# Trailing sums of the pooling group: shifted matmuls on TensorE, or a running-sum scan on VectorE

### What is the reference?

```python
POOL_WINDOWS = (2, 4, 8, 16)

def multiscale_pool(p, w_pool, scale):
    B, S, _ = p.shape
    pf = p.astype(jnp.float32)
    cs = jnp.cumsum(pf, axis=1)
    count = jnp.arange(1, S + 1, dtype=jnp.float32)[:, None]
    outs = []
    for gi, win in enumerate(POOL_WINDOWS):
        lo, hi = gi * POOL_GROUP_DIM, (gi + 1) * POOL_GROUP_DIM
        c = cs[..., lo:hi]
        lagged = jnp.pad(c[:, :S - win], ((0, 0), (win, 0), (0, 0)))
        mean = (c - lagged) / jnp.minimum(count, float(win))
        outs.append(mean - pf[..., lo:hi])
    d = jnp.stack(outs, axis=2)
    y = jnp.einsum('bsgc,gcd->bsgd', d, w_pool.astype(jnp.float32)).reshape(B, S, D_POOL)
    return (y * scale.astype(jnp.float32)).astype(p.dtype)
```

### Which lines change?

The weights are no longer scaled. VectorE forms the trailing sum of each group by a scan over PB and PB shifted by the window (add the one, subtract the other), with the last column carried to the next segment in WSC. One further pass scales the sum and subtracts the token, into DF. TensorE then has one matmul a group. In segment 0 the first columns are divided by the true count.

```diff
@@ buffers
-        DFB = sb("DFB", [128, 16], BF16)
-        WPA = sb("WPA", [128, 4, 128], BF16)
-        WPB = sb("WPB", [128, 4, 128], BF16)
+        WS = sb("WS", [128, 512], F32)
+        WSC = sb("WSC", [128, 4], F32)
+        DF = [sb(f"DF{i}", [128, 512], BF16)[:, :] for i in range(2)]
@@ TensorE, pool
                     for p in range(4):
-                        win = 2 ** (p + 1)
-                        c0 = win - 1 if s == 0 else 0
                         bu = B.nb()
                         ps = bank(bu, act_yp, g * 4 + p + 1)
-                        q.wait_ge(act_pb, g * 4 + p + 1)
-                        if s:
-                            q.wait_ge(dve_pb_head, l * 12 + (s - 1) * 4 + p + 1)
-                        e.matmul(ps[:, c0:512], lhsT=WPA[:, p, :], rhs=PB[:, p, 16 + c0:528], start=True, stop=False)
-                        for j in range(1, win):
-                            ins = e.matmul(ps[:, c0:512], lhsT=WPB[:, p, :], rhs=PB[:, p, 16 + c0 - j:528 - j], start=False, stop=j == win - 1)
-                        if s == 0:
-                            q.wait_ge(dve_first, (l * 4 + p) * 3 + 3)
-                            ins = e.matmul(ps[:, 0:c0], lhsT=WPC[:, p, :], rhs=DFB[:, 0:c0], start=True, stop=True)
-                        ins.then_inc(full[bu[0]], 1)
+                        q.wait_ge(dve_df, g * 4 + p + 1)
+                        e.matmul(ps[:, :], lhsT=WPC[:, p, :], rhs=DF[p % 2], start=True, stop=True).then_inc(full[bu[0]], 1)
@@ ScalarE, pool
                         q.wait_ge(dve_phalo, l * 12 + (s - 1) * 4 + p + 1 if s else l * 12)
+                        if g:
+                            q.wait_ge(dve_df, (g - 1) * 4 + p + 1)
                         e.activation(out=PB[:, p, 16:528], in_=ps[:, :], func=AF.Identity).then_inc(act_pb, 1)
@@ VectorE, pool
                     for p in range(4):
                         B.nb()
+                        if g:
+                            q.wait_ge(dve_df, (g - 1) * 4 + p + 1)
+                        if s == 0:
+                            e.memset(PB[:, p, 0:16], 0.0).then_inc(dve_pb_head, 1)
                         if s:
                             q.wait_ge(dve_phalo, l * 12 + (s - 1) * 4 + p + 1)
                             e.tensor_copy(out=PB[:, p, 0:16], in_=PHALO[:, p, :]).then_inc(dve_pb_head, 1)
                         if s < 3:
                             q.wait_ge(act_pb, g * 4 + p + 1)
-                            q.wait_ge(dve_pb_head, l * 12 + s * 4 - 4 + p + 1 if s else l * 12)
+                            q.wait_ge(dve_pb_head, g * 4 + p + 1)
                             e.tensor_copy(out=PHALO[:, p, :], in_=PB[:, p, 512:528]).then_inc(dve_phalo, 1)
                     outs = [B.nb() for _ in range(4)]
-                    if s == 0:
-                        for p in range(4):
...
+                    for p in range(4):
+                        win = 2 ** (p + 1)
+                        n = g * 4 + p
+                        q.wait_ge(act_pb, n + 1)
+                        q.wait_ge(dve_pb_head, n + 1)
+                        q.wait_ge(dve_df, n)
+                        q.wait_ge(dve_ws, 2 * n)
+                        e.tensor_tensor_scan(out=WS[:, :], data0=PB[:, p, 16:528], data1=PB[:, p, 16 - win:528 - win],
+                                             initial=0.0 if s == 0 else WSC[:, p:p + 1], op0=ALU.add, op1=ALU.subtract).then_inc(dve_ws, 1)
+                        q.wait_ge(dve_ws, 2 * n + 1)
+                        e.tensor_copy(out=WSC[:, p:p + 1], in_=WS[:, 511:512]).then_inc(dve_ws, 1)
+                        if p >= 2:
+                            bank(outs[p - 2])
+                        elif g:
+                            q.wait_ge(act_yp, (g - 1) * 4 + p + 3)
+                        c0 = win - 1 if s == 0 else 0
+                        if c0:
...
+                        e.scalar_tensor_tensor(out=DF[p % 2][:, c0:512], in0=WS[:, c0:512], scalar=1.0 / win, in1=PB[:, p, 16 + c0:528],
+                                               op0=ALU.mult, op1=ALU.subtract).then_inc(dve_df, 1)
```

More of the change, by code:

```diff
@@ L216, in build @@
         dve_first = sem("dve_first")
+        dve_ws = sem("dve_ws")
+        dve_df = sem("dve_df")
         act_yp = sem("act_yp")
@@ L942, in dve_program @@
                         q.wait_ge(wp_landed, 16 * (l + 1))
-                        for p in range(4):
-                            win = 2 ** (p + 1)
-                            e.tensor_scalar(out=WPA[:, p, :], in0=WPF[:, p, :], scalar1=1.0 / win - 1.0, scalar2=None, op0=ALU.mult)
-                            e.tensor_scalar(out=WPB[:, p, :], in0=WPF[:, p, :], scalar1=1.0 / win, scalar2=None, op0=ALU.mult)
                         e.tensor_copy(out=WPC[:, :, :], in_=WPF[:, :, :]).then_inc(dve_wp, 1)
@@ new lines, in dve_program @@
+                    for p in range(4):
[15 more added lines that the diff above has]
+                        if c0:
+                            m = l * 4 + p
+                            q.wait_ge(dve_first, 2 * m)
+                            e.tensor_tensor(out=CS[:, 0:c0], in0=WS[:, 0:c0], in1=INVC[:, 0:c0], op=ALU.mult).then_inc(dve_first, 1)
+                            q.wait_ge(dve_first, 2 * m + 1)
+                            e.tensor_tensor(out=DF[p % 2][:, 0:c0], in0=CS[:, 0:c0], in1=PB[:, p, 16:16 + c0], op=ALU.subtract).then_inc(dve_first, 1)
+                        e.scalar_tensor_tensor(out=DF[p % 2][:, c0:512], in0=WS[:, c0:512], scalar=1.0 / win, in1=PB[:, p, 16 + c0:528],
+                                               op0=ALU.mult, op1=ALU.subtract).then_inc(dve_df, 1)
```

### What does the profiler show before the change?

The page is one execution under the profiler, slowest core; times in us unless marked ns, Lnnn a source line. Parts: engine busy times, 40 slices in busy tenths (PEclk is TensorE's granted clock), DMA queues, the critical chain, the costliest instruction groups (busy, mean ns, idle before and its releaser), DMA issues.

```text
span 4248.9 us, 49892 instructions; the slowest of 8 cores (4229.9 to 4248.9 us)
## 1 busy us (share of the span) xinstructions
PE 3353.7 (79%) x16067; PEld 1532.1 (36%) x16067; DVE 1717.8 (40%) x3880; ACT 1619.8 (38%) x2687; POOL 155.4 (4%) x205
## 2 busy tenths in 40 slices
PE   5667779998766669999767666999975676799993
PEld 3333334443222334444323233444422332344442
DVE  3434343334454344333544443433345434433345
ACT  3344541113653444112455534211255445321135
POOL 0000000000000000000000000000000000000000
PEclk8778889999877789999878777999987787899996
DMA  6435412223323342222324334122233343222201
GB/s 136 57 50 70 60 30 40 40 40 40 53 41 50 53 67 40 39 33 35 47 40 63 46 52 67 24 40 40 40 43 50 50 69 47 45 40 40 40 1 79
DMA packets 179504, 206.32 MB, mean 49 GB/s; under 512 B 8344, under 2 KB 158648, under 8 KB 179256
## 3 DMA queue, kind: packets, MB, share of 16 engines
q0 software_dynamic: 170816, 184.63, 30.8%
q1 hardware_dynamic: 8440, 18.50, 1.2%
HBM read 379.08 MB, written 8.65 MB: 91 GB/s over the span
## 4 chain that ended last, share of the span: by engine, by line
PE 68%; ACT 14%; DVE 8%; issue 5%; DMA 3%; DVEq 0%; ACTq 0%; POOL 0%; SPq 0%; POOLq 0%
PE PS L641 21%; PE PS L652 21%; PE PS L463 8%; PE PS L614 6%; PE PS L517 3%; ACT XB L803 3%; ACT XF L805 2%; PE PS L547 2%; ACT RB L789 2%; ACT HN L771 2%; PE PS L559 2%; DMA ARENA<-x 1%; DMA GW<-w_in 1%; ACT RSQ L790 1%; DVE SM L1020 1%
## 5 line engine op out<-in xcount | busy, mean ns | idle before, releaser
L652 PE MATMUL PS<-ARENA,RG 128*128 128x512 bf16 x4096 | 887.3, 379 | 0.0
L641 PE MATMUL PS<-XB,RG 128*128 128x512 bf16 x4096 | 886.6, 379 | 0.3
L810 ACT ACTIVATE HR<-PS 128x512 bf16<-128x512 f32 x512 | 302.8, 596 | 1176.3 <-PE PS L641 1165.9
L641 PEld LDWEIGHTS PS<-XB,RG 128*128 128x128 bf16 x4096 | 400.7, 98 | 483.5 <-issue 1.4
L652 PEld LDWEIGHTS PS<-ARENA,RG 128*128 128x128 bf16 x4096 | 400.7, 98 | 482.7 <-issue 0.2
L1092 DVE TENSOR_TENSOR XF<-XF,PS 128x512 f32<-128x512 f32 x512 | 322.9, 682 | 497.7 <-PE PS L652 497.7
L463 PE MATMUL PS<-XB,RG 128*128 128x512 bf16 x2048 | 515.8, 408 | 0.0
L1082 DVE TENSOR_TENSOR ARENA<-HR 128x512 bf16<-128x512 bf16 x512 | 217.3, 425 | 604.6 <-ACT HR L810 603.2
L517 PE MATMUL PS<-ARENA,DG 128*128 128x512 bf16 x512 | 154.3, 431 | 207.2 <-DVE ARENA L912 103.8
L463 PEld LDWEIGHTS PS<-XB,RG 128*128 128x128 bf16 x2048 | 209.3, 104 | 278.2 <-issue 76.4
L803 ACT ACTIVATE XB<-XF,PRMT 128x512 bf16<-128x512 f32 x256 | 205.3, 802 | 231.2 <-DVE XF L1076 230.8
(11 more groups left out here) (150 smaller groups left out, 2916.4 us busy)
## 6 DMA issues: line engine op xcount, KB each, us to landing
RG<-w_in POOLq DMA_DIRECT2D x80, 1024.0 KB, 10.9
RG<-w_ff POOLq DMA_DIRECT2D x64, 1024.0 KB, 13.4
RG<-w_out POOLq DMA_DIRECT2D x32, 1024.0 KB, 10.4
ARENA<-x SPq DMA_DIRECT2D x16, 512.0 KB, 5.8
y<-ARENA SPq DMA_DIRECT2D x16, 512.0 KB, 2.7
WPF<-w_pool SPq DMA_DIRECT2D x4, 256.0 KB, 2.8
gscr<-G SPq DMA_DIRECT2D x16, 16.0 KB
GI<-gscr SPq DMA_DIRECT2D x16, 8.0 KB, 1.5
```

The lines of the kernel that those rows point to most:

```text
L641: ins = e.matmul(ps[:, :], lhsT=W1[j // 4][:, k, (j % 4) * 128:(j % 4 + 1) * 128], rhs=XB[:, k, tb * SEG:(tb + 1) * SEG], start=k == 0, st ...
L652: ins = e.matmul(ps[:, :], lhsT=W2[j // 4][:, j % 4, m * 128:(m + 1) * 128], rhs=H[:, j, tb * SEG:(tb + 1) * SEG], start=j == 0, stop=j == 7)
L810: e.activation(out=HR[j % 2][:, :], in_=ps[:, :], func=AF.Relu).then_inc(act_hr, 1)
```

### How long did it take before?

| | value |
|---|---|
| three timed runs | 4249.73, 4504.0, 4523.3 us (median 4504.0) |
| the profiled execution's own time | 4249.97 us |
| its span, slowest core (8 cores: 4229.9 to 4248.9) | 4248.9 us |
| TensorE matmuls busy | 3353.7 us, 79% |
| VectorE busy | 1717.8 us, 40% |
| ScalarE busy | 1619.8 us, 38% |
| shifted matmuls (L545, L547) | x480, median 379 ns |
| mean granted clock of TensorE | 0.878 of full |
| TensorE in the chain that ended last | 68% |

### What did the forecast say?

TensorE was taken to set the pooling phase's pace before, and to wait for VectorE's serial rounds after; 46 - 6 + 28 = +68 us on the profiled 4250 us gave 4318 us, range 4270 to 4375.

### Did it help?

New time over old: 1.0178, so slower.

The changed kernel takes 1.0178 times as long as the kernel before, 95% interval 1.0134 to 1.0222; its profiled execution took 4327.64 us (span 4326.5 us) against 4249.97 us. The four timed executions of the changed kernel were 4323.16, 4327.64, 4612.09 and 4785.63 us; in the last two the cores of one die or of both show a lower granted clock (0.75 to 0.83 against 0.86), and they lift the median to 4469.86 us, so all comparisons here use the undisturbed ones.

What follows compares the result with a forecast made beforehand.

Steps and rivals of the forecast that it cites:

- The mechanism: Pooling phase: TensorE, in-order, waits for VectorE's four serial rounds before its last matmul; value matmuls start 3.8 us later.
- The step that failed: Pooling, VectorE: rounds of 2.1 us each; in segment 3 they start behind the first projection and hide, gaining 6 us.
- The term in the sum for segments 0 to 2: Twelve pooling phases with halo saves before the first scan: value matmuls 3.8 us later each, 46 us in all.
- the strongest way to no slowdown: VectorE's scan takes one ordinary pass, 0.69 us; round 1.6 us, clock hardly falls, about 4260 us; no separate chance given.
- The 1.5 us a phase: Segment 3 pooling: no halo saved, rounds hide behind projections; four phases gain some 1.5 us each, 6 us.
- The fallen clock: Value matmuls behind TensorE's 9 us wait: half clock for about 4 us loses 2 us a phase, 24 to 32 us.
- The three terms: Sum over pooling and value phases: 46 us for late value matmuls, minus 6 for segment 3, plus 28 for clock.

### Why was the prediction right or wrong?

The forecast was 4318 us, 68 more than before; the executions compared took 4323 to 4328 us, the profiled one 77 more than before. The mechanism held. The step that failed is the size of VectorE's rounds (scan, carry copy, scaling pass) against what should cover them: they were put at 2.1 us and took 2.36 us, and they did not hide behind the projections of 1.73 us in segment 3, where a gain of 6 us was forecast and 6.6 us were lost. The term in the sum for segments 0 to 2 was 4 us too small for the same reason.

- TensorE would wait for VectorE in its in-order queue, and the wait would be worth more than the 26 matmuls a phase it was spared. Right, and the main cause: the spared matmuls were worth 90 us, and TensorE sat idle 136 us for DF, 123.5 us more than in the same stretches before. With the four pool matmuls moved behind the value projections, and all the work kept, the kernel took 4229 us and not 4325, which is 0.5% less than before the change. The added VectorE work by itself is the smaller part: put into the kernel before and left unread, it cost 22 us in all, 21 of them in three phases with layer-norm passes behind the rounds; after the change those three phases lost 2.5 to 3.0 us each.
- Segments 0 to 2 would lose 46 us ahead of the value matmuls, with rounds that start behind the halo saves. They lost 49.8 us. Under it, a round was put at 2.1 us and took 2.36: the scan of 512 columns took 1.28 us where 1.15 was estimated, the scaling pass the 0.69 us assumed, and the carry copy with the handoffs 0.39 us, not 0.25. Four rounds and twelve phases make that 12 us, and it is partly luck that only 4 us show: the first scan started some 0.3 us sooner than the end of the last halo save, which was taken as the start, and segment 0 of layers 1 to 3 lost 2.4 to 2.8 us and not 3.8. The start behind the halo saves was right, and it alone was worth 40 us: with the save moved into each round the kernel took about 4287 us.
- The Trainium skill's page "DVE: opcode table, instruction layouts, handler registers and perf-mode slots", section "6. Datapath and trigger behaviour", says that the built-in scan runs at half throughput. The trace agrees in kind: 1.28 us for the scan against 0.69 us for a pass over as many columns. With that the strongest way to no slowdown, a scan at one ordinary pass and a time of about 4260 us, was closed.
- In segment 3, where no halo is saved, the rounds would hide and four phases gain 6 us. This step failed. It gained 2.7 us ahead of the value matmuls and lost 9.3 us of clock behind them, a net loss of 6.6 us. The 1.5 us a phase had no working: rounds hidden in full would have given back all 26 matmuls, 5.6 us a phase. The rounds did start behind the first projection, but each takes 2.36 us against 1.73 us of a projection, so they fell behind by the time the projections ended, as VectorE's timeline of the changed kernel shows (layer 1, segment 3; the projections end near 1584):

```profile
1579.58 1.28 DVE L959 TENSOR_TENSOR_SCAN WS<-ARENA,WSC 128x512 f32<-128x512 bf16 x1 [1.62 <-ACT ARENA L738]
...
1586.67 1.28 DVE L959 TENSOR_TENSOR_SCAN WS<-ARENA,WSC 128x512 f32<-128x512 bf16 x1 [0.17 <-DVE DF L974]
1588.05 0.15 DVE L962 COPY WSC<-WS 128x1 f32<-128x1 f32 x1
1588.16 0.69 DVE L974 SCALAR_TENSOR_TENSOR DF<-WS,ARENA 128x512 bf16<-128x512 f32 x1
```

- The fallen clock would cost 24 to 32 us, taken as 28. The stretch behind the first value matmul grew by 25.8 us (the 9.3 us of segment 3 are in it), and with filler matmuls set into the wait it grew by 0.9 us, while the stretch ahead stayed 44.6 us longer than before: right, and shown. The Trainium skill's page "TensorE: Matmul & The Clock Gate", section "What's actually happening", puts it as "the default state is throttled, and activity releases the throttle"; the run with filler agrees, at a granted clock of 1.00 over the value matmuls of every phase, where the changed kernel had 0.72 to 0.86.
- The three terms as measured, 49.8 less 2.7 and plus 25.8, make 73 us of the 77.6 us between the two spans. On the eight cores, each beside the same core before, the span grew by 74 us in the mean, so little is left over. On the cores that the pages show the largest part of it, 8.1 us, is in segment 1, from the gate matmuls to the end of the key transposes, and it is the clock: in layer 1 TensorE waits 3.67 us ahead of the same matmuls in both kernels, and the projections behind them run at full clock before and at half after. First the kernel before, then the changed one:

```profile
1238.22 1.02 PE L517 MATMUL PS<-ARENA,DG 128*128 128x512 bf16 x4 [3.67 <-DVE ARENA L912]
1239.09 1.89 PE L463 MATMUL PS<-XB,RG 128*128 128x512 bf16 x8
```

```profile
1257.80 1.86 PE L519 MATMUL PS<-ARENA,DG 128*128 128x512 bf16 x4 [3.67 <-DVE ARENA L906]
1259.46 3.62 PE L465 MATMUL PS<-XB,RG 128*128 128x512 bf16 x8
```

  Over layers 1 to 3 and eight cores, this stretch of segment 1 takes over 66 us in 4 of 24 cases before and in 15 of 24 after, and about 64 to 65 us in the others. It does not simply go with VectorE's load: with the rounds unread, and with the values first, it is 10 of 24, with filler matmuls 19 and with the halo save in the round 20. What decides between the two, and whether the change makes the slow form more frequent, one trace of each kernel does not show; in the mean over the cores it is some 3 us.

### What carries over to other kernels?

Work taken off an engine is a gain only if the engine does not wait for the replacement: set the serial chain on the other engine, from the instant its inputs exist, against the time that was freed, and look at what stands ahead of that chain in its in-order queue. If the chain is longer, put independent work between producer and consumer; here, moving four matmuls behind the value projections turned a loss of 1.8% into a gain of 0.5%. And count the clock: a wait on TensorE of several microseconds was paid again, by about half of its net price, in the phase behind it.

### What did the runs show of the hardware?

- Filler matmuls that compute nothing of use, set into TensorE's wait, kept the granted clock at 1.00 over the matmuls behind the wait (0.72 to 0.86 without them) and were worth 25 us of 4326.
- One stretch of TensorE's queue comes fast or slow from core to core, in every kernel here. In segment 1 of layers 1 to 3, from the gate matmuls to the end of the key transposes, the kernel before takes 64.3 to 65.2 us at a mean granted clock of 0.86 to 0.89, or 66.7 to 67.5 us at 0.85; TensorE's idle time in segment 1 is 82 us over the four layers on every core. A difference of 3 us in one core's trace should be looked for on the other cores before it is put down to a change.
- A halo save of 16 columns takes 0.17 us in 40 of 48 cases and 0.42 to 0.53 us in the other 8, in the changed kernel, and the 8 are all under a DMA issue on GpSimd; one save under such an issue took 0.17 us. The kernel before has 40 and 8 as well (0.47 to 0.60 us). The save shown above at 1448.66 ends at 1449.08, and this issue at 1449.11:

```profile
1448.23 0.88 POOL L303 DMA_DIRECT2D RG<-w_in  x1 [6.90 <-PE PS L465]
```

- The scan behind that save is recorded as starting 0.11 us after it (1448.77), while the save shows 0.42 us: shown durations overlap, and the starts are what a chain is added up from.
- The scan with its start value read from a column took 1284 ns, with a constant 1225 ns (48 and 16 instructions), 59 ns more.
